# A third set of gathered tokens and paired expert tiles in a two-block kernel with product-key experts

**Profile.** One profiled execution on the slowest core, in us unless ns is written; L12 is line 12 of the kernel. 1 busy time (PEld: TensorE's weight loads), 2 busy tenths in 40 slices (PEclk: granted clock), 3 DMA queues, 4 the chain that ended last, 5 costly groups with the idle time before them and its releaser, 6 DMA issues. The chain is left out here.

```text
span 1925.2 us, 33780 instructions
## 1 busy us (share of the span) xinstructions
PE 1872.6 (97%) x13147; PEld 1756.6 (91%) x13147; DVE 1253.7 (65%) x2927; ACT 494.6 (26%) x1709; POOL 362.3 (19%) x309
## 2 busy tenths in 40 slices
PE   8999999999999999999999989999999999999998
PEld 6877789999999999999988567899999999999998
DVE  6228465998888845434598974238997888544344
ACT  3013302324454411000311024012235454100002
POOL 0000000133333211111000640000333233111110
PEclk9999999999999999999999999999999999999999
DMA  7763378999999999999643120379999999999996
GB/s 307 284 241 142 125 269 340 402 415 401 414 409 415 413 407 414 414 414 413 227 159 131 66 99 1 110 284 388 416 398 409 410 414 415 404 414 414 413 414 249
DMA packets 125486, 619.66 MB, mean 322 GB/s; under 512 B 14941, under 2 KB 17149, under 8 KB 83473
## 3 DMA queue, kind: packets, MB, share of 16 engines
q1 hardware_dynamic: 91264, 382.77, 50.9%
q0 software_dynamic: 31344, 226.22, 28.7%
q10 hardware_dynamic: 2720, 8.52, 1.2%
HBM read 614.84 MB, written 2.62 MB: 321 GB/s over the span
## 5 line engine op out<-in xcount | busy, mean ns | idle before, releaser
L1246 PE MATMUL bank<-expert_coef,ring 128*128 128x152 f32 x4096 | 535.0, 293 | 5.5 <-DMA ring<-in_uv 5.4
L1246 PEld LDWEIGHTS bank<-expert_coef,ring 128*128 128x128 f32 x4096 | 530.3, 190 | 8.4 <-DMA ring<-in_uv 7.8
L1217 PE MATMUL bank<-h,ring 128*128 128x152 f32 x3584 | 481.9, 293 | 1.5 <-ACT expert_coef L1372 1.5
L1165 POOL DMA_INDIRECT expert_rows<-in_uv,pair_index x208 | 291.8, 1403 | 959.1 <-DVE pair_sum L1556 533.4
L1217 PEld LDWEIGHTS bank<-h,ring 128*128 128x128 f32 x3584 | 468.5, 190 | 1.9 <-issue 1.9
L1545 DVE CUSTOM_DVE_ANT_0 expert_rows<-expert_rows,h_tokens 128x1024 f32<-128x1024 f32 x192 | 234.3, 1220 | 205.3 <-DMA expert_rows<-in_uv,pair_index 204.9
L1556 DVE SCALAR_TENSOR_TENSOR pair_sum<-expert_rows,pair_coef,pair_sum 128x1024 f32<-128x1024 f32 x192 | 246.1, 1282 | 50.0 <-ACT pair_coef L1396 48.7
L1394 ACT ACTIVATE pair_act<-pair_dot 128x1 f32<-128x1 f32 x208 | 42.2, 203 | 660.7 <-DVE pair_dot L1545 660.6
L1181 PE MATMUL bank<-h,ring 128*128 128x128 f32 x1024 | 117.1, 275 | 0.0
L1181 PEld LDWEIGHTS bank<-h,ring 128*128 128x128 f32 x1024 | 116.0, 192 | 0.1
L1380 ACT ACTIVATE work<-work,choice 128x128 f32<-128x128 f32 x304 | 97.2, 406 | 0.0
(11 more groups left out here) (415 smaller groups left out, 2079.2 us busy)
## 6 DMA issues: line engine op xcount, KB each, us to landing
ring<-in_uv SPq DMA_DIRECT2D x256, 512.0 KB, 12.9
ring<-in_ut SPq DMA_DIRECT2D x224, 512.0 KB, 10.8
ring<-in_dense SPq DMA_DIRECT2D x92, 1024.0 KB, 4.8
expert_coef<-in_ut SPq DMA_DIRECT2D x32, 512.0 KB, 7.9
ada<-in_ada SPq DMA_DIRECT2D x8, 1024.0 KB, 23.8
ada_late<-in_ada ACTq DMA_DIRECT2D x7, 1024.0 KB, 4.7
ada_late<-in_ada SPq DMA_DIRECT2D x5, 1024.0 KB, 11.6
ada<-in_ada POOLq DMA_DIRECT2D x4, 1024.0 KB, 16.0
```

Of the source, the lines that this page charges most:

```text
L1165: pool.indirect_dma_start(rows[:, p % BUFFERS, :], None, table, bass.IndirectOffsetOnAxis(pindex[:, p:p + 1], 0))\
L1217: ins = nc.tensor.matmul(k.bank[e % 4][:, 0:DENSE], w[:, kk, :], k.h[:, kk, SPREAD_END:TOK], start=kk == 0, stop=kk == KD - 1)
L1246: ins = nc.tensor.matmul(down_bank(i), w[:, i * P:(i + 1) * P], A[:, e, :], start=e == 0 and i % 3 == 0, stop=e == NB - 1, skip_group_chec ...
```

**Timings so far.**

| what | value |
|---|---|
| median of 3 runs | 1925.98 us (1924.2 to 1943.0) |
| span of the profiled execution, which is its own time | 1925.2 us |
| TensorE matmul busy | 1872.6 us, 97% of the span |
| weight load busy | 1756.6 us, 91% |
| VectorE busy | 1253.7 us, 65% |
| ScalarE / GpSimd busy | 494.6 us / 362.3 us |
| DMA moved | 619.66 MB, mean 322 GB/s |
| of it, hardware queue q1 | 382.77 MB in 91264 packets |
| of it, software queue q0 (gathers) | 226.22 MB in 31344 packets |

**Reference program.**

```python
s1, i1 = top_k(s[:, :, 0], 16)
s2, i2 = top_k(s[:, :, 1], 16)
top_s, pos = top_k(s1[..., :, None] + s2[..., None, :], 16)
eidx = take_along_axis(i1 * 128 + i2, pos)
g    = softmax(top_s)
pre  = einsum('cd,chkd->chk', h, u[eidx])
out  = einsum('chk,chkd->cd', g * gelu(pre), v[eidx])   # u, v: (16384, 1024) f32
```

**Change tried.** The number of dense columns goes from 152 to 148, and the gathered pairs of a layer from 104 to 108, in three sets of 4 tokens. Up and v tiles lie in two new tables with two tiles side by side, so that one DMA of 1 MB moves 8 KB per partition; the v tiles came as 4 KB halves of the rows of the gather table. The semaphores and waits of the ring go by twos. In the list of the ups, five more steps have a pair, and GpSimd's wait on the downs goes from 59/20 to 56/20 tiles per pair.

```diff
-SHARED, SETS = 4, 2
-FRONT = GATHERED + SHARED
+SHARED, SETS = 4, 3
+FRONT = GATHERED + 2 * SHARED
+SET_ORDER = (0, 2, 1)
...
-SHARED_TOKENS_AFTER = (4, 8)
+SHARED_TOKENS_AFTER = (4, 8, 12)
...
+RING_UPS = tuple(e for e in range(NKEYS) if e not in AHEAD_UPS)
+UP_PAIRS, DOWN_PAIRS, AHEAD_PAIRS = len(RING_UPS) // 2, NKEYS // 2, AHEAD // 2
...
-        order = [("u", e) for e in range(NKEYS) if e not in AHEAD_UPS] + [("v", e) for e in range(NKEYS)]
-        for side, e in order:
-            LOADS.append((side + name[-1], e, unit, 1))
-            unit += 1
+        for side, pairs in (("u", range(AHEAD_PAIRS, AHEAD_PAIRS + UP_PAIRS)), ("v", range(DOWN_PAIRS))):
+            for at in pairs:
+                LOADS.append((side + name[-1], at, unit, 2))
+                unit += 2
...
-        dst, src = k.ring[:, slot, :], k.args["uv" + what[1]][at * P:(at + 1) * P, D:]
-    sp.dma_start(dst, src).then_inc(k.w_loaded[slot], 16)
+    dst = k.ring[:, slot:slot + size, :].rearrange("p a n -> p (a n)")
+    sp.dma_start(dst, k.args[table][at, :, :]).then_inc(k.w_loaded[slot], 16)
...
-    turn_at = GATES_FROM + 1 + 2 * (Q - EARLY_PAIRS)
-    def pairs_in(e):
-        if e <= GATES_FROM or (e - GATES_FROM) % 2 == 0 or e == turn_at:
-            return []
-        return [EARLY_PAIRS + (e - GATES_FROM) // 2 - (1 if e > turn_at else 0)]
+    slots = [e for e in range(GATES_FROM + 1, NB) if (e - GATES_FROM) % 2 or (e - GATES_FROM) % 14 == 8]
+    turn_at = slots.pop(Q - EARLY_PAIRS)
+    pairs_in = lambda e: [EARLY_PAIRS + slots.index(e)] if e in slots else []
...
-    late = EARLY_PAIRS + (NB - GATES_FROM) // 2 - 1
+    late = EARLY_PAIRS + len(slots)
...
-                       + [(k.pre, e + 1) for e in range(NB) if e not in AHEAD_UPS]
-                       + [(k.w_used, e + 1) for e in range(NB)], after=load_ahead)
+                       + [(k.pre, RING_UPS[2 * c + 1] + 1) for c in range(UP_PAIRS)]
+                       + [(k.w_used, 2 * c + 2) for c in range(DOWN_PAIRS)], after=load_ahead)
...
-                        pool.wait_ge(k.w_used.sem, k.w_used.at(59 * (p - late - 1) // 20))
+                        pool.wait_ge(k.w_used.sem, k.w_used.at(56 * (p - late - 1) // 20))
...
                 def down(e):
-                    arrived(k, pe, NC2 + NR + e)
+                    if e % 2 == 0:
+                        arrived(k, pe, DOWNS_AT + e // 2)
...
                     if p == late + 3:
                         shared_tokens(0)
-                        widen(1)
+                        widen(SET_ORDER[1])
                     if p == late + 5:
                         shared_tokens(1)
+                        widen(SET_ORDER[2])
+                    if p == NP:
+                        act.wait_ge(k.dotted.sem, k.dotted.at(NP))
+                        shared_tokens(2)
...
+        ups = a[u][0].reshape(NKEYS, P, KD, P).transpose(0, 3, 2, 1).reshape(NKEYS, P, D)[list(AHEAD_UPS + RING_UPS)]
+        for side, x in (("ut", ups), ("vt", a[v][0].reshape(NKEYS, P, D))):
+            tables[side + s] = np.ascontiguousarray(x.reshape(NKEYS // 2, 2, P, D).transpose(0, 2, 1, 3)).reshape(NKEYS // 2, P, 2 * D)
```

More of the change, by code:

```diff
@@ L198, in load @@
     slot = unit % HALVES
[L199 to L203, removed]
-        dst, src = k.ring[:, slot, :], k.args["uv" + what[1]][at * P:(at + 1) * P, D:]
-    sp.dma_start(dst, src).then_inc(k.w_loaded[slot], 16)
+    table = {"dense": "dense", "u": "ut" + what[-1], "v": "vt" + what[-1]}[what if what == "dense" else what[0]]
+    dst = k.ring[:, slot:slot + size, :].rearrange("p a n -> p (a n)")
+    sp.dma_start(dst, k.args[table][at, :, :]).then_inc(k.w_loaded[slot], 16)
 def refill(k, sp, n, used, counts, after=None):
@@ L1034, in peer_layer @@
     LISTS, HALF = PH, PH // 2
-    NR = NKEYS - AHEAD
-    in_ring = lambda e: e - sum(1 for a in AHEAD_UPS if a < e)
+    UPS_AT, DOWNS_AT, NEXT_AT = NC2, NC2 + UP_PAIRS, NC2 + UP_PAIRS + DOWN_PAIRS
     GROUP, BUF = 4, 4
@@ L1096, in peer_layer @@
         assert all(e * DENSE <= i * D and e < GATES_FROM for i, e in enumerate(AHEAD_UPS))
-        best, best_f = above(LISTS, PK), above(LISTS, PK)
+        best, best_f = sb("best", [P, LISTS, PK])[:, :, :], sb("best_place", [P, LISTS, PK])[:, :, :]
         cand, code, left, best_code = above(HALF, NCAND), above(HALF, NCAND), above(HALF, NCAND), above(HALF, NBEST)
-        top, posf, tot = above(PH, PK), above(HALF, PK), above(2, PH)
+        top, posf, tot = sb("top_sums", [P, PH, PK])[:, :, :], above(HALF, PK), above(2, PH)
         found = above(HALF * 8 * NCAND)
@@ L1118, in peer_layer @@
         wide = work[:, 0:D]
-        htok_shared, acc_shared = (work[:, 2 * D:3 * D], htok_back[:, :]), (work[:, 3 * D:4 * D], extra[:, :])
+        htok_shared = (work[:, 2 * D:3 * D], htok[:, :], htok_back[:, :])
+        acc_shared = (work[:, 3 * D:4 * D], work[:, D:2 * D], extra[:, :])
         sq = work[:, 0:KD * TOK].rearrange("p (k t) -> p k t", t=TOK)
@@ L1137, in load_ahead @@
                 def load_ahead(c):
-                    if c < AHEAD:
-                        sp.dma_start(ahead_tile(c), k.args["ut" + layer][AHEAD_UPS[c], :, :]).then_inc(k.ahead_loaded[c], 16)
+                    if c % 2 == 0 and c // 2 < AHEAD_PAIRS:
+                        dst = flat[:, c * D:(c + 2) * D]
+                        sp.dma_start(dst, k.args["ut" + layer][c // 2, :, :]).then_inc(k.ahead_loaded[c // 2], 16)
                 sp.dma_start(rows[:, BUFFERS - 1, :], k.args["dense"][DENSE_AT["keys" + layer], :, :]).then_inc(k.keys_dma, 16)
-                refill(k, sp, NC2 + NR + NB, None,
+                refill(k, sp, NEXT_AT, None,
                        [(k.tile_ready, 2 * c + 2) for c in range(NC2)]
-                       + [(k.pre, e + 1) for e in range(NB) if e not in AHEAD_UPS]
-                       + [(k.w_used, e + 1) for e in range(NB)], after=load_ahead)
+                       + [(k.pre, RING_UPS[2 * c + 1] + 1) for c in range(UP_PAIRS)]
+                       + [(k.w_used, 2 * c + 2) for c in range(DOWN_PAIRS)], after=load_ahead)
                 if last:
@@ L1206, in up @@
                         i = AHEAD_UPS.index(e)
-                        pe.wait_ge(k.ahead_loaded[i], 16 * int(layer))
+                        if i % 2 == 0:
+                            pe.wait_ge(k.ahead_loaded[i // 2], 16 * int(layer))
                         w = ahead_tile(i)
                     else:
-                        arrived(k, pe, NC2 + in_ring(e))
-                        w = chunk(k, NC2 + in_ring(e))
+                        i = RING_UPS.index(e)
+                        if i % 2 == 0:
+                            arrived(k, pe, UPS_AT + i // 2)
+                        w = chunk(k, UPS_AT + i // 2)[:, i % 2 * D:(i % 2 + 1) * D]
                     w = w.rearrange("p (k n) -> p k n", n=P)
@@ L1243, in down @@
                         pe.wait_ge(k.geld.sem, k.geld.at(e + 1))
-                    w = chunk(k, NC2 + NR + e)
+                    w = chunk(k, DOWNS_AT + e // 2)[:, e % 2 * D:(e % 2 + 1) * D]
                     for i in range(KD):
@@ L1254, in total, with shared_tokens @@
                                             start=kk == 0, stop=kk == KD - 1)
-                def shared_tokens(m):
-                    pe.wait_ge(k.widened.sem, k.widened.at(m + 1))
+                def shared_tokens(o):
+                    pe.wait_ge(k.widened.sem, k.widened.at(o + 1))
                     for n in range(2):
                         for i in range(4):
-                            ins = nc.tensor.transpose(k.bank[2 * m + n][:, i * P:(i + 1) * P],
+                            ins = nc.tensor.transpose(k.bank[2 * (o % 2) + n][:, i * P:(i + 1) * P],
                                                       wide[:, (4 * n + i) * P:(4 * n + i + 1) * P], k.const[:, C_ID])
@@ L1264, in flip_gathered @@
                 def flip_gathered():
-                    pe.wait_ge(k.copied.sem, k.copied.at(6))
+                    pe.wait_ge(k.copied.sem, k.copied.at(4 + 2 * SETS))
                     pe.wait_ge(k.summed.sem, k.summed.at(1))
@@ L1271, in sum_front @@
                 def sum_front():
-                    pe.wait_ge(k.added.sem, k.added.at(NP + SHARED))
+                    pe.wait_ge(k.added.sem, k.added.at(NP + 2 * SHARED))
                     for i in range(KD):
-                        at = i % 4 * P + GATHERED
-                        ins = nc.tensor.matmul(k.bank[i // 4][:, at:at + SHARED], acc_shared[0][:, i * P:(i + 1) * P],
-                                               k.const[:, C_QUARTER], start=True, stop=True)
+                        for m in range(2):
+                            at = i % 4 * P + GATHERED + m * SHARED
+                            ins = nc.tensor.matmul(k.bank[i // 4][:, at:at + SHARED], acc_shared[m][:, i * P:(i + 1) * P],
+                                                   k.const[:, C_QUARTER], start=True, stop=True)
                         if i % 4 == 3:
@@ L1282, in sum_back @@
```

(31 more changed lines are left out.)

**Estimate beforehand.** The prediction took TensorE and full DMA engines to bound both expert stages together, with most of TensorE's 28 us lost to DMA. Net DMA work +3 us and stage ends -8 us gave -5 us, about 1921 us, range 1899 to 1937.

**After the run.** The edit cost 2.0% of the run time.

The changed kernel takes 1962.01 us (median of 4, 1957.17 to 1968.71) beside 1925.09 us for the kernel before: 1.0195 of its time, 95% interval 1.0163 to 1.0227. The profiled execution spans 1955.4 us, 30.2 us more than the one before. Its mean granted TensorE clock is 0.992 and that of the other three 0.984 to 0.987, so about 7 us of the 37 us are not in the profile that is read here; of 26 later executions of the kernel before, four show 0.984 too, at 1939.7 to 1943.4 us, where the changed kernel took 1968.7 us, so it is slower at either clock.

A forecast was written before the change was run, and what follows sets the result against it.

The forecast's parts named there:

- The step that failed: Gated ups: the five pairs moved there only shift load inside a stretch whose DMA is full; no separate cost given.
- TensorE's 28 us from fewer columns: Both expert stages: 4 of 152 columns fewer in 8192 records, 3.4 ns each, about 28 us; most lost to DMA.
- The gain from 8 KB pieces: Tile loads of both layers: 268 MB at 411 instead of 401 GB/s cost 17 us less.
- The four added gathers: DMA of each layer: four more gathers, 8.4 MB in all, cost 20 us; net DMA work +3 us.
- The ends of the stages: Last expert matmuls, where DMA had gone quiet: the end follows the last landing more closely, about 4 us per layer gained.
- The wait at the third set's transposes: After down 12: transposes may hold TensorE some 3 us, which the DMA can use to catch up.
- The way to slower that the forecast named: Tile loads and ring: 8 KB pieces no faster, paired ring runs dry; 1944 us; slower by over 1% given 0.08.
- Its other term, stalls of TensorE at the third set: Downs, within the slower case: third set stalls TensorE while the paired ring's smaller lead runs dry, +6 us of stalls.

**Why the prediction was wrong.**

The forecast was 1921 us, with a range of 1899 to 1937 us; the kernel took 1962 us, 1.0195 of its time before (1.0163 to 1.0227).

**The main cause.** In each layer the change puts five more gathers, 5 MB, beside the gated ups (the stretch from the first gate matmul to the first down, "the gated stretch"). There the DMA was already full: before, 78.86 MB in 190.9 us, with the shares of the two DMA queues summing to 1.01. After, it is 84.22 MB in 202.0 us, again with the engines full. With the five pairs moved back beside the downs and all else as changed, the stretch took 187.0 us, which is TensorE's own pace at 148 columns, and the kernel 1941.8 us, 20 us less. With the pairs left in place and 4.7 MB of tiles left out of the stretch it took 192.8 us and the kernel 1941.3 us. So more than half of the 37 us is what the five pairs cost at that place. Of the 15 us that the stretch stands above TensorE's pace, 9 go with the bytes; most of the other 6 come with the five pairs in ScalarE's list, which give three tiles in a row a pair each: TensorE still waited 8 us for ScalarE in the two layers with the bytes gone, and 0.6 us with the pairs moved. This bunching was not tried by itself.

**The step that failed.** The forecast said that the five pairs "only shift load inside a stretch whose DMA is full" and gave them no price. It counted the DMA work of a layer as one sum. But the stretches can lend each other only what the buffers hold: 8 tiles of ring, 4 MB, and 4 buffers of gathered rows, another 4 MB. Load moved into a full stretch lengthens it by nearly its whole time (5.2 MB at 417 GB/s are 12.6 us, measured +11.1 and +11.6 us), and the stretch that gives it up must be bound by the same thing to give it back. The downs did not: up to down 120 they grew by 4.7 and 5.6 us though they now had 40 gathers issued instead of 41. In layer 1 their DMA moved 1.7 MB more all the same, 107.72 for 106.04 MB, tiles and gathers alike, which fits a start with late gathers and a drained ring; and at 411 GB/s it was not full, as it dipped to 229 GB/s behind the third set's transposes and to 338 GB/s at the end. The last seven downs grew as well.

**TensorE's 28 us from fewer columns.** The fewer columns were worth 28 us of TensorE, and the forecast rightly called them mostly lost, since both limits met. They show only in the ups ahead of the gates, 2.6 and 4.3 us. That TensorE is no longer the limit cannot be read from matmul busy time, which is 95% of the span. The Trainium skill says in "Perfetto Trace Analysis", section Identifying the Most-Contended Engine, that matmul busy time is not a good measure of the distance from roofline because matmuls are pipelined, and names MFU and the busy share of the weight loads instead. Here both busy shares fell by 2 points (97 to 95 and 91 to 89%), so this trace doesn't tell the two apart. The count of records does show it: 1506 in the 190.9 us of the gated stretch before, 1498 in 202.0 us after.

**The gain from 8 KB pieces.** The forecast took 17 us off for tiles that move in pieces of 8 instead of 4 KB. The rate was sized well: tiles were to move at 411 instead of 401 GB/s, and the hardware queue moved 39.56 MB in 47.4% of 202.0 us, 413 GB/s. But not all of it lies on the path. With the pieces as the only change the kernel took 0.9983 of before (0.9948 to 1.0018), as TensorE then held the pace. The Trainium skill gives 425 GB/s for a 16 MB transfer into SBUF by one core alone in "DMA: Bandwidth & Descriptors", section Bandwidth; the fullest windows of 50 us here, 421 GB/s, come near it.

**The four added gathers.** The forecast set their 8.4 MB, 20 us, against those 17 us, for net +3 us. With the five pairs back beside the downs, the most even placement tried, the kernel was still 17 us above before; with 4.2 MB a layer taken out of the downs besides it was 1929.7 us, some 5 us above. So these bytes cost 12 us where they lie, and the 17 us did not come to meet them. With the pairs back, the gated stretch and the downs of layer 1 moved 190.55 for 184.90 MB, at 419 instead of 413 GB/s. The 5.65 MB more are 13.5 us, and the faster rate gives back 6.8 us: 6.7 us net in this layer and 8.0 us in the other, not 3 us in both.

**The ends of the stages.** The forecast let them give 4 us per layer, because the DMA was quiet there before. They cost 3.1 and 4.6 us. The quiet DMA, which was read as slack, is TensorE's own time: the last loads wait for ring slots, eight tiles ahead. And the third set doubles the matmuls of 4 columns that sum the gathered tokens, 32 records instead of 16, 3.5 instead of 1.7 us. What follows them ran at a lower clock in the changed kernel. The timeline of TensorE before, at those sums and the downs behind them in layer 1:

```profile
919.38 1.87 PE L1275 MATMUL bank<-const,work 128*128 128x4 f32 x16
921.12 6.45 PE L1246 MATMUL bank<-expert_coef,ring 128*128 128x152 f32 x48
```

After:

```profile
931.07 3.66 PE L1276 MATMUL bank<-const,work 128*128 128x4 f32 x32
934.59 7.96 PE L1246 MATMUL bank<-expert_coef,ring 128*128 128x148 f32 x48
```

The same 48 records, with fewer columns each, took 7.96 instead of 6.45 us.

**The wait at the third set's transposes.** It was foreseen at some 3 us after down 12, to be made up by the DMA. The wait came (6.0 us in both layers together), but was not all made up: with TensorE standing, GpSimd waited 8.5 us for a down before its next gather, and the DMA fell to a share of 0.79 for 10 us. With the transposes eight downs later the dip was gone and the downs were 1.6 and 3.0 us shorter; the kernel's time, 1953.4 us, has too wide an interval to price it.

The way to slower that the forecast named, pieces that are no faster and a ring by twos that runs dry, did not come about: with 8 KB pieces and the paired ring as the only change there was no loss, and TensorE's waits for tiles at the downs fell from 5.4 to 2.2 us. Its other term, stalls of TensorE at the third set, did, at 6.0 us.

Two things stay open. Some 5 us are left when the pairs are back and the four gathers' bytes are gone; they may lie in the clock, the doubled sums or the third set's other work, and neither the clock nor the sums were tried by themselves. And the clock takes a part in all rows: over the two gated stretches the changed kernel shows 0.99 and 0.98, where the kernel before and both runs with the stretch relieved show 1.00. By these figures that is an estimated 2 and 4 us of TensorE's time; whether it lengthened a stretch whose DMA was full is not shown.

**What to carry to other kernels.**

Where two engines are both full, add up the load for each stretch between two points that order fixes, and not for the kernel: what is moved into a full stretch costs nearly its whole time, and is given back elsewhere only if the same limit holds there and the buffers between them can carry it. Follow a wait booked on an engine with an ordered list back to its first cause; here 21.6 us on ScalarE began with gathers that came later than the list asked for them. How long one gather takes is not enough to tell: with the five pairs beside the downs it was 14.0 us as well, and the wait was 0.6 us. A cheap way to tell bytes from order is to leave out loads and keep every instruction and wait.

**What the runs showed of the hardware.**

The clock granted to TensorE often fell after stretches in which it stood or ran only matmuls of 4 columns. Changed kernel, the downs behind the sums in both layers; columns: window, length, PE, PEld, DVE, ACT and POOL busy, PEclk, DMA share, GB/s.

```profile
934.60:942.40 7.80, 7.80 (x51) 7.80 (x51) 3.45 (x7) 5.85 (x14) 0.00 (x0) 0.78 0.38 129
1925.00:1933.00 8.00, 8.00 (x40) 8.00 (x41) 3.21 (x7) 3.62 (x5) 0.00 (x0) 0.60 0.00 0
```

The kernel before, with 16 such records instead of 32:

```profile
921.10:927.40 6.30, 6.30 (x50) 6.30 (x50) 4.97 (x13) 3.13 (x7) 0.00 (x0) 1.00 1.02 416
1897.50:1904.00 6.50, 6.50 (x52) 6.50 (x53) 4.72 (x12) 3.64 (x7) 0.00 (x0) 1.00 0.87 353
```

A mean of 0.60 over 8 us is part of the time at 1.2 GHz and part at 2.4 GHz, and 40 records went through instead of some 64 (at the pace of the row from 1897.50 us). It does not always happen. With the five pairs back beside the downs, again with 32 records, one layer shows it and the other does not:

```profile
924.80:931.00 6.20, 6.20 (x51) 6.20 (x51) 2.46 (x7) 4.96 (x14) 0.00 (x0) 1.00 0.63 230
...
1908.20:1914.50 6.30, 6.30 (x38) 6.30 (x39) 2.38 (x7) 2.78 (x6) 0.00 (x0) 0.73 0.28 116
```

The clock falls behind a stall at the gates as well (changed kernel, 490 to 500 us: 41 records, clock 0.89):

```profile
490.00:500.00 10.00, 6.19 (x41) 5.96 (x41) 6.64 (x11) 2.99 (x14) 1.87 (x2) 0.89 1.02 422
```

So a starved TensorE loses a little more than its waits. The Trainium skill tells of this in "TensorE: Matmul & The Clock Gate", Part 1: the clock is halved when the array has been idle and freed by activity. The rows agree for the stalls. They show besides that 32 records of 4 columns, with the engine booked busy throughout, are followed by a lower clock in some executions, 0.60 to 0.78 here, and by the full one in others; 16 of them were not in the two layers of the kernel before.
